# Last normalisation moved into the gathered experts' stage, tile by tile

## The edit

The stage `final_norm` is removed. In `peer`, ScalarE squares tile t-1 and takes its root at the end of the first unit of tile t. VectorE takes the reciprocal in that tile's second unit, scales the tile in place two groups later, and SyncE stores it. The last tile is added, squared, scaled and stored in halves of 512 columns, with a one-column Sqrt on ScalarE ahead of its squares. The gain is loaded at the start of the stage. The normalised input `h` keeps two tiles instead of four.

```diff
@@ -2341,10 +2341,10 @@
     GROUPS_OF = K // GR
     LAST = K // 8 - 1
     with ctx:
-        h = sb("h", [P, NT, D]); ht = sb("ht", [P, KC, S])
+        h = sb("h", [P, 2, D]); gain_f = sb("gain_f", [P, D]); junk = sb("junk", [P, D]); ht = sb("ht", [P, KC, S])
         sb("keys_and_gain", [P, 2 * PEER_HEADS * PEER_KEYS + D])
         rows = sb("rows", [P, SL, 2 * D]); diag = sb("diag", [P, SL, P])
-        ms = sb("ms", [P, NT]); rstd = sb("rstd", [P, NT]); eps = sb("eps", [P, 1])
+        ms = sb("ms", [P, NT]); rstd = sb("rstd", [P, NT]); eps = sb("eps", [P, 1]); ms_f = sb("ms_f", [P, NT + 1]); rstd_f = sb("rstd_f", [P, NT])
         qt = sb("qt", [P, 2, 2, P]); sc = sb("sc", [P, 2, 2, PEER_KEYS])
         val = sb("val", [P, 2, K]); idx = sb("idx", [P, 2, K], U32); idxf = sb("idxf", [P, 2, K])
         cand = sb("cand", [P, K * K]); top = sb("top", [P, K]); pos = sb("pos", [P, K], U32)
@@ -2353,9 +2353,11 @@
         dot = sb("dot", [P, SL]); act_out = sb("gelu", [P, SL])
         acc = ps("acc", [P, 2, 2, W]); turned = ps("turned", [P, 2, W]); qps = ps("qps", [P, 4, P]); sps = ps("sps", [P, 4, PEER_KEYS])
         (eps_set, root, ready, turn, ht_moved, queried, q_moved, scored, s_moved, seen, chosen, subbed, exped,
-         dotted, gelu, coef, v_used, t_done, x_added, chain_s, act_s) = (sem(n) for n in (
+         dotted, gelu, coef, v_used, t_done, x_added, chain_s, act_s,
+         gain_f_landed, last_squared, last_summed, root_f, out_ready, stored) = (sem(n) for n in (
             "eps_set", "root", "ready", "turn", "ht_moved", "queried", "q_moved", "scored", "s_moved", "seen",
-            "chosen", "subbed", "exped", "dotted", "gelu", "coef", "v_used", "t_done", "x_added", "chain", "act_chain"))
+            "chosen", "subbed", "exped", "dotted", "gelu", "coef", "v_used", "t_done", "x_added", "chain", "act_chain",
+            "gain_f_landed", "last_squared", "last_summed", "root_f", "out_ready", "stored"))
         gathered = [sem(f"gathered{s}") for s in range(SL)]
         block = ctx.enter_context(nc.Block())
         ident = env.const("ident")
@@ -2364,6 +2366,14 @@
         def _(sp):
             for j in range(1, 4):
                 env.load(sp, d["peer_wq"], j * W, W)
+            sp.dma_start(gain_f[:], d["normf_g"].partition_broadcast(P)).then_inc(gain_f_landed, 16)
+            for t in range(NT - 1):
+                sp.wait_ge(out_ready, t + 1)
+                sp.dma_start(d["out"][t * P:(t + 1) * P, :], env.x[:, t, :]).then_inc(stored, 16)
+            for q in range(2):
+                sp.wait_ge(out_ready, NT + q)
+                sp.dma_start(d["out"][(NT - 1) * P:, q * W:(q + 1) * W], env.x[:, NT - 1, q * W:(q + 1) * W]).then_inc(stored, 16)
+            sp.wait_ge(stored, 16 * (NT + 1))
 
         @block.gpsimd
         def _(pool):
@@ -2387,7 +2397,7 @@
                     pe.wait_ge(ht_moved, 2 * t)
                 for q in range(2):
                     for i in range(4):
-                        last = nc.tensor.transpose(turned[:, q, i * P:(i + 1) * P], h[:, t, (4 * q + i) * P:(4 * q + i + 1) * P], ident)
+                        last = nc.tensor.transpose(turned[:, q, i * P:(i + 1) * P], h[:, t % 2, (4 * q + i) * P:(4 * q + i + 1) * P], ident)
                     last.then_inc(turn, 1)
 
             def query(u, side):
@@ -2472,7 +2482,15 @@
                     act.wait_ge(turn, 2 * t + q + 1)
                     nc.scalar.copy(ht[:, 4 * q:4 * q + 4, t * P:(t + 1) * P], turned[:, q, :].rearrange("p (k c) -> p k c", k=4)).then_inc(ht_moved, 1)
 
-            chain(nc.scalar.activation(h[:, NT - 1, :], env.x[:, 0, :], ACT.Square, accum_out=ms[:, 0:1]))
+            def root_of(t):
+                nc.scalar.activation(rstd_f[:, t:t + 1], ms_f[:, t:t + 1], ACT.Sqrt, bias=eps[:], scale=1.0 / D).then_inc(root_f, 1)
+
+            def square_out(t):
+                act.wait_ge(x_added, t + 1)
+                chain(nc.scalar.activation(junk[:], env.x[:, t, :], ACT.Square, accum_out=ms_f[:, t:t + 1]))
+                root_of(t)
+
+            chain(nc.scalar.activation(junk[:], env.x[:, 0, :], ACT.Square, accum_out=ms[:, 0:1]))
             act.wait_ge(eps_set, 1)
             nc.scalar.activation(rstd[:, 0:1], ms[:, 0:1], ACT.Sqrt, bias=eps[:], scale=1.0 / D).then_inc(root, 1)
             turned_out(0)
@@ -2481,7 +2499,7 @@
                 if u < 3:
                     score_out(u)
             for t in range(1, NT):
-                chain(nc.scalar.activation(h[:, NT - 1, :], env.x[:, t, :], ACT.Square, accum_out=ms[:, t:t + 1]))
+                chain(nc.scalar.activation(junk[:], env.x[:, t, :], ACT.Square, accum_out=ms[:, t:t + 1]))
             nc.scalar.activation(rstd[:, 1:], ms[:, 1:], ACT.Sqrt, bias=eps[:], scale=1.0 / D).then_inc(root, 1)
             exp_gates(0)
             exp_gates(1)
@@ -2493,12 +2511,23 @@
                     nc.scalar.activation(act_out[:, n % SL:n % SL + GR], dot[:, n % SL:n % SL + GR], ACT.Gelu_apprx_tanh).then_inc(gelu, 1)
                     if g == 5 and u + 3 < UNITS:
                         score_out(u + 3)
+                if head == 0 and t:
+                    square_out(t - 1)
                 if u + 2 < UNITS:
                     exp_gates(u + 2)
                 if u + 4 < UNITS:
                     query_out(u + 4)
                 if head == 3 and t + 1 < NT:
                     turned_out(t + 1)
+            chain(nc.scalar.activation(junk[:, 0:1], eps[:], ACT.Sqrt))
+            for q in range(2):
+                act.wait_ge(x_added, NT + q)
+                chain.also(nc.scalar.activation(junk[:, q * W:(q + 1) * W], env.x[:, NT - 1, q * W:(q + 1) * W], ACT.Square,
+                                                accum_out=ms_f[:, NT - 1 + q:NT + q]))
+            chain.wait()
+            act.sem_inc(last_squared, 1)
+            act.wait_ge(last_summed, 1)
+            root_of(NT - 1)
 
         @block.vector
         def _(dve):
@@ -2557,11 +2586,18 @@
                 chain(nc.vector.tensor_scalar(cut, cut, gsum[:], None, ALU.mult))
 
             def norm_tile(t):
-                nc.vector.scalar_tensor_tensor(h[:, t, :], env.x[:, t, :], rstd[:, t:t + 1], gain[:], ALU.mult, ALU.mult).then_inc(ready, 1)
+                nc.vector.scalar_tensor_tensor(h[:, t % 2, :], env.x[:, t, :], rstd[:, t:t + 1], gain[:], ALU.mult, ALU.mult).then_inc(ready, 1)
 
             def add_tile(t):
                 dve.wait_ge(t_done, t + 1)
                 nc.vector.tensor_tensor(env.x[:, t, :], env.x[:, t, :], acc[:, t % 2].rearrange("p a n -> p (a n)"), ALU.add).then_inc(x_added, 1)
+
+            def out_scale(t):
+                dve.wait_ge(root_f, t + 1)
+                chain(nc.vector.reciprocal(rstd_f[:, t:t + 1], rstd_f[:, t:t + 1]))
+
+            def out_rows(t, cut):
+                nc.vector.scalar_tensor_tensor(env.x[:, t, cut], env.x[:, t, cut], rstd_f[:, t:t + 1], gain_f[:, cut], ALU.mult, ALU.mult).then_inc(out_ready, 1)
 
             nc.vector.memset(eps[:], EPS).then_inc(eps_set, 1)
             dve.wait_ge(root, 1)
@@ -2578,7 +2614,7 @@
                     for n in range(n0, n0 + GR):
                         dve.wait_ge(gathered[n % SL], (n // SL + 1) * 16)
                         left = rows[:, n % SL, 0:D]
-                        nc.vector.tensor_tensor_reduce(left, left, h[:, t, :], 1.0, 0.0, ALU.mult, ALU.add, dot[:, n % SL:n % SL + 1]).then_inc(dotted, 1)
+                        nc.vector.tensor_tensor_reduce(left, left, h[:, t % 2, :], 1.0, 0.0, ALU.mult, ALU.add, dot[:, n % SL:n % SL + 1]).then_inc(dotted, 1)
                     if g == 0:
                         normalise(u)
                     dve.wait_ge(gelu, u * GROUPS_OF + g + 1)
@@ -2594,43 +2630,24 @@
                         norm_tile(t + 1)
                     if g == 1 and head == 0 and t:
                         add_tile(t - 1)
-            add_tile(NT - 1)
-
-
-def final_norm(env):
-    nc, d = env.nc, env.d
-    ctx, sb, ps, sem = stage(nc, "fin")
-    with ctx:
-        junk = sb("junk", [P, D]); ms = sb("ms", [P, NT]); eps = sb("eps", [P, 1]); g_row = sb("g_row", [P, D]); y = sb("y", [P, NT, D])
-        landed, eps_set, root, act_chain, chain_s, ready, stored = (sem(n) for n in (
-            "landed", "eps_set", "root", "act_chain", "chain", "ready", "stored"))
-        block = ctx.enter_context(nc.Block())
-
-        @block.sync
-        def _(sp):
-            sp.dma_start(g_row[:], d["normf_g"].partition_broadcast(P)).then_inc(landed, 16)
-            for t in range(NT):
-                sp.wait_ge(ready, t + 1)
-                sp.dma_start(d["out"][t * P:(t + 1) * P, :], y[:, t, :]).then_inc(stored, 16)
-            sp.wait_ge(stored, 16 * NT)
-
-        @block.scalar
-        def _(act):
-            chain = Chain(act, act_chain)
-            for t in range(NT):
-                chain(nc.scalar.activation(junk[:], env.x[:, t, :], ACT.Square, accum_out=ms[:, t:t + 1]))
-            act.wait_ge(eps_set, 1)
```

(30 more changed lines are left out.)

## What the kernel has to compute

```python
def rmsnorm(x, g):
    xf = x.astype(jnp.float32)
    y = xf * lax.rsqrt(jnp.mean(xf * xf, axis=-1, keepdims=True) + EPS)
    return (y * g.astype(jnp.float32)).astype(x.dtype)

# the end of the second block; x is (1, 512, 1024), float32
x = x + peer_ffn(rmsnorm(x, norm2_g), peer_wq, peer_k1, peer_k2, peer_u, peer_v)
return rmsnorm(x, normf_g)

# peer_ffn, for each token and each of its 8 heads x 16 chosen experts:
a = gelu(einsum("ckd,cd->ck", peer_u[ec], h)) * gates
out = einsum("ck,ckd->cd", a, peer_v[ec])
```

## Baseline

| what | value |
| --- | --- |
| time, median of 3 runs | 3682.18 us (3681.05 to 3682.71) |
| span of the profiled execution | 3689.0 us |
| TensorE matmul busy | 3354.4 us (91%) |
| VectorE busy | 2895.0 us (78%) |
| ScalarE busy | 1388.8 us (38%) |
| gathers (queue q0) | 562.07 MB, 37.1% of 16 engines' span |
| last addition to `x_res` starts | 3671.59 us |

### Profiler output for the unedited kernel

The page is one execution under the profiler, slowest core; times in us unless marked ns, Lnnn a source line. Parts: engine busy times, 40 slices in busy tenths (PEclk is TensorE's granted clock), DMA queues, the critical chain, the costliest instruction groups (busy, mean ns, idle before and its releaser), DMA issues. The chain is left out here.

```text
span 3689.0 us, 39821 instructions
## 1 busy us (share of the span) xinstructions
PE 3354.4 (91%) x13968; PEld 2302.6 (62%) x13968; DVE 2895.0 (78%) x4727; ACT 1388.8 (38%) x1708; POOL 714.4 (19%) x720
## 2 busy tenths in 40 slices
PE   7999989999999999997999999888888888888876
PEld 5878757878777778774877777644344434334432
DVE  5776579999999999994896464588888888888785
ACT  2244347777777777772233451111111111111111
POOL 0000000000000000001000100144444444444442
PEclk9998989999999999997999999999999999999999
DMA  7421179999999999994324112599999999999997
GB/s 283 142 98 80 28 256 372 377 377 372 382 370 384 371 381 373 380 343 152 101 82 137 46 58 97 227 421 421 417 410 411 416 415 407 421 415 413 417 416 320
DMA packets 253605, 1105.94 MB, mean 300 GB/s; under 512 B 21057, under 2 KB 30657, under 8 KB 187585
## 3 DMA queue, kind: packets, MB, share of 16 engines
q1 hardware_dynamic: 166114, 521.20, 39.0%
q0 software_dynamic: 80640, 562.07, 37.1%
q10 hardware_dynamic: 6720, 20.97, 1.4%
HBM read 1071.15 MB, written 33.03 MB: 299 GB/s over the span
## 5 line engine op out<-in xcount | busy, mean ns | idle before, releaser
L2437 PE MATMUL peer_acc<-peer_rows,peer_diag 128*128 128x512 f32 x2048 | 971.7, 622 | 225.6 <-DVE peer_diag L2586 225.3
L1720 DVE TENSOR_TENSOR moe_w_lo<-ring,moe_w_hi 128x2048 fp32r<-128x2048 f32 x384 | 861.3, 2285 | 36.9 <-ACT moe_w_hi L1636 36.9
L2437 PEld LDWEIGHTS peer_acc<-peer_rows,peer_diag 128*128 128x128 f32 x2048 | 385.0, 197 | 750.0 <-issue 405.4
L1636 ACT ACTIVATE moe_w_hi<-ring 128x2048 fp32r<-128x2048 f32 x384 | 713.8, 1914 | 116.1 <-DMA ring<-in_exp_w 76.6
L2376 POOL DMA_INDIRECT peer_rows<-in_peer_uv,peer_ids x512 | 574.4, 1122 | 922.0 <-PE peer_acc L2437 683.2
L2581 DVE CUSTOM_DVE_ANT_0 peer_rows<-peer_rows,peer_h 128x1024 f32<-128x1024 f32 x512 | 618.4, 1223 | 158.2 <-DMA peer_rows<-in_peer_uv,peer_ids 149.9
L2493 ACT ACTIVATE peer_gelu<-peer_dot 128x2 f32<-128x2 f32 x256 | 52.0, 203 | 1128.1 <-DVE peer_dot L2581 1128.1
L1501 POOL COPY moe_col<-slots 128x1 uint32 (+1 forms) x32 | 53.5, 1672 | 1061.2 <-PE moe_tp L1530 959.4
L2586 DVE TENSOR_SCALAR peer_diag<-consts_sb,peer_gelu,peer_gates 128x128 f32<-128x128 f32 x512 | 162.6, 394 | 68.4 <-ACT peer_gelu L2493 67.3
L1547 PE MATMUL moe_yp<-moe_w_hi,moe_hidt_hi 128*128 128x512 f32 x512 | 168.6, 410 | 2.9 <-DVE moe_hidt_lo L1715 2.9
L241 DVE TENSOR_TENSOR mix_lo<-ring,mix_hi 128x2048 fp32r<-128x2048 f32 (+1 forms) x52 | 116.4, 2252 | 61.5 <-ACT mix_hi L232 61.2
(11 more groups left out here) (473 smaller groups left out, 5798.6 us busy)
## 6 DMA issues: line engine op xcount, KB each, us to landing
ring<-in_exp_w SPq DMA_DIRECT2D x384, 1024.0 KB, 7.3
ring<-in_w_in SPq DMA_DIRECT2D x38, 1024.0 KB, 5.3
y_rows<-moe_y ACTq DMA_DIRECT2D x32, 512.0 KB
z<-in_ada_w SPq DMA_DIRECT2D x12, 1024.0 KB
ring<-in_ada_w SPq DMA_DIRECT2D x4, 2048.0 KB, 14.6
ring<-in_w_out SPq DMA_DIRECT2D x8, 1024.0 KB, 5.0
ring<-in_peer_wq SPq DMA_DIRECT2D x4, 2048.0 KB, 11.2
peer_rows<-in_peer_uv,peer_ids POOLq DMA_INDIRECT x512
```

Of the source, the lines that this page charges most:

```text
L1636: nc.scalar.activation(w_hi[:, slot, :], env.ring[:, slot, :], ACT.Copy).then_inc(hi_done, 1)
L1720: nc.vector.tensor_tensor(w_lo[:, slot, :], env.ring[:, slot, :], w_hi[:, slot, :].bitcast(F32), ALU.subtract).then_inc(lo_done, 1)
L2437: last = nc.tensor.matmul(acc[:, t % 2, q, :], diag[:, n % SL], rows[:, n % SL, D + q * W:D + (q + 1) * W], start=first, stop=final)
```

## A guess before measuring

The prediction took saturated transfer engines (busy share 1.01) to bound the gathered experts' stage and a 17.4 us serial chain the end. Its terms, -9.8 + 3.8 + 0.5 = -5.5 us, gave 3676.7 us, between 3673.0 and 3680.0.

## Measured

New time over old: 0.9979, so close to no change.

The changed kernel takes 3674.87 us (median of 11 runs, 3671.93 to 3680.98), the kernel before 3682.18 us in as many (3680.07 to 3692.57): 7.3 us less. The ratio is 0.9979, with a 95% interval of 0.9971 to 0.9987, which is 4.8 to 10.7 us. The profiled execution of the changed kernel has a span of 3672.5 us.

A forecast was written before the change was run, and what follows sets the result against it.

The forecast's parts named there:

- The end: Behind the last addition: serial chain of 17.4 us loses barrier, three of four squares and scalings, and root's table load; 9.8 us gained.
- The stores: Inside the gathered experts' stage: three added stores of 512 KB at 410 GB/s cost 1.28 us each, 3.8 us together.
- The load of the gain: At the start of the gathered experts' stage: counted as hidden, with no cost.
- ScalarE and VectorE at the tile boundaries: Gathered experts' stage: ScalarE's added 2.8 us makes Gelu about 1.2 us late three times; gather buffers absorb most, 0.5 us left.
- The way to a slower kernel that was named: Three tile boundaries: gathers stall by ScalarE's 2.8 and VectorE's 1.28 us; with stores 16 us against 9.8, about 3688; no own chance.
- The table load for the root: ScalarE at three unit boundaries: each load of the root's table takes 1.28 us, within 2.8 us of added work.
- The total: Whole kernel: -5.5 us to 3676.7 us; chances 0.24 faster by over 0.2%, 0.71 within, 0.05 slower.

## Afterwards

### Why the prediction was right, and where its sizes were off

The prediction was 3676.7 us, 5.5 less than before, within 3673.0 to 3680.0. Measured were 3674.87 us, 7.3 less. The main cause is the shorter chain behind the last addition, 17.4 us before and 7.66 after; part of this gain is given back in the stage ahead, the gathered experts' stage, which became 4.0 us longer by the three stores that it now carries.

- **The end.** The prediction said that 9.8 us would go from the chain behind the last addition: the barrier, three of four squares and scalings, and the table load. The trace shows 9.75 us. That they agree so closely is luck in part: to the first scaling the prediction had 2.8 us where 2.97 were measured, for the scalings 1.3 where it was 1.42, and from there to the end 3.5 where it was 3.27. With only the last tile put back into a stage of its own behind a barrier, the end was 10.7 us long, so about 6.7 us of the gain are the three tiles' work that moved into the stage. The other 3.0 us are the barrier, the table load and a wait of 0.6 us for the gain, which only that run had; the halves are worth about 0.1 us, by an estimate from the rows.
- **The stores.** The prediction priced each of the three stores inside the stage at its bytes over the rate of the saturated transfer engines, 512 KB at 410 GB/s, 1.28 us. With twelve further stores of the same size the stretch from the first gather to the last addition grew from 1309.9 to 1324.9 us, 1.25 us for each. Without the three stores it was 1304.8 us, about as short as before the change (1305.9), while it was 1308.0 to 1309.9 us in each of the three kernels that store each of these tiles once. The load of the gain, which the prediction counted at nothing, cost nothing that shows: from the first load of the stage's weights to the first gather it is 45.7 us with it and without it. By the Trainium skill, "DMA: Bandwidth & Descriptors", section "Issuing engines are not separate DMA queues", transfers issued from different engines run on the same 16 transfer engines and interleave. The runs agree: stores from SyncE's queue took their full time from the gathers of GpSimd's queue, 1.25 us each.
- **ScalarE and VectorE at the tile boundaries.** The prediction let Gelu come 1.2 us late three times and counted 0.5 us for it in all, because the gather buffers absorb the rest. At the first boundary Gelu came 1.0 us later, and VectorE waited 0.77 us for it where it had a gap of 0.04 us before. Its next wait for a gathered row was 0.67 us instead of 1.25, so the delay was absorbed for the most part, as the prediction said. What is left cannot be told from nothing: with squares, roots and scalings of the three tiles left out and the stores kept, the stretch was 1309.6 instead of 1309.9 us, and with all of that work but without the stores it was 1.1 us shorter than before the change. Both differences are below the 1.9 us by which two kernels with the same work in this stage differed, so the 0.5 us are neither confirmed nor refuted. The way to a slower kernel that was named, a stall of the gathers by all of ScalarE's and VectorE's added work, did not come about, since the gathers kept the transfer engines at a share of 1.01 meanwhile.
- **The table load for the root.** The prediction took 1.28 us for each load of the square root's table on ScalarE, from the trace. The Trainium skill, "ScalarE: Activation LUTs", section "What ACT_TABLE_LOAD costs", gives 1283 ns for the load and 1380 ns more for a drain. The first figure agrees with the 1.28 us in the trace. The second is not to be seen here: the load starts at 2726.02 us, 0.01 us after the square's last instruction, and the root follows it at 2727.32, 1.30 us after. The measurement decides.
- **The total.** The terms that the traces show, 9.75 and 4.0 us, make 5.7 us; the times give 7.3, with an interval of 4.8 to 10.7. The 1.6 us between them are not explained. They are smaller than what executions differ by: the first gather started at 2365.7 us in the profiled execution before and at 2354.9 after, and as the last 45.7 us ahead of it are the same in both, the difference arose in the earlier stages, whose work is unchanged. The changed kernel and the one with its last tile in a stage of its own, with the same work inside the gathered experts' stage, were 1309.9 and 1308.0 us long there. The prediction gave 0.24 to a gain of over 0.2% and 0.71 to one within it. The measured gain is 0.21% by the ratio and 0.20% by the two medians, with an interval of 0.13 to 0.29%, so the runs do not decide between the two.

### What to carry to other kernels

Work that waits behind a long loop can go inside it, but it is to be priced by what the loop is saturated with: here added arithmetic cost nothing that shows beside the 1.9 us by which two executions differed, and added bytes their full time, 1.25 us for each 512 KB. What is left behind the loop is a chain of small dependent steps, and there removing a stage boundary with its barrier, and loading the function table and the gain early, gave most of 3.0 us for one tile; working in halves gave next to nothing. A difference as small as these terms is read from a stretch of the trace between two fixed events; the total time scatters by more.

### What was not expected of the hardware

The halves are dearer than half of a whole: the square of 512 columns took 0.61 to 0.63 us and of 1024 columns 1.04 to 1.06, and the pair of half scalings took 1.42 us where a whole one takes 1.28. A store from one queue is paid at about the same price whether it comes alone or five at a time beside the gathers (4.0 us for three stores, which two executions' difference of 1.9 us makes rough, and 1.25 us for each of twelve more), without the rate in GB/s changing by more than 2 between the stretches with one store and those with five.
